# A dilated unit behind every fifth other unit instead of every fourth, always first of the two in its visit

## What was changed

A D unit is put behind the F unit whose number is in `place`. Before, set m had its twelve behind F units 2, 6, 10, ..., 46 of slot 9 + m (counted from 0). Now it has them behind the last F unit of slot 8 + m and behind F units 4, 9, ..., 54 of slot 9 + m. The stream positions of D units were odd and even in turn; now all are even, so each is the first unit of its pair. Everything that is placed by these positions moves along (the bias table's exponential 8 units ahead of a set, a set's loads 2 units behind the last unit of the set before, and its closing steps 3, 4 and 6 units behind).

```diff
-        LEAD, STEP = 2, 4
+        LEAD, STEP = -1, 5
         place = {slot_fend[8 + m] + LEAD + STEP * i for m in range(8) for i in range(NDIL)}
         assert len(place) == ND and max(place) < NF - 8
```

## The program it belongs to

```python
# forgetting attention, 8 heads of 64: causal over the whole sequence
s = einsum('bhqd,bhkd->bhqk', qi, k) * scale + ci[..., :, None] - c[..., None, :]
s = where(key_pos[None, :] <= q_pos[:, None], s, -inf)
o_fox = softmax(s) @ v

# dilated attention, 8 heads: three branches (window, dilation) = (128, 1), (512, 4), (2048, 16)
s = einsum('bhrnqd,bhrnkd->bhrnqk', qs, kk) * Dh ** -0.5 + bias_of_distance
e = exp(where(band, s, -inf) - m)
out, lse = (e / e.sum(-1)) @ vv, m + log(e.sum(-1))
o_dil = sum over branches of softmax(lse) * out
x = x + rmsnorm(concat(o_fox, o_dil) @ w_out)
```

## Baseline

| | |
|---|---|
| median of 3 runs | 2654.8 us (2649.58 to 2776.04) |
| the profiled execution | 2652.64 us |
| its span, slowest core | 2651.0 us |
| spans of the 8 cores | 2627.8 to 2651.0 us |
| PE busy | 2265.7 us (85%) |
| ACT busy | 1582.2 us (60%) |
| DVE busy | 1086.2 us (41%) |
| share of PE in the chain that ended last | 65% |
| ACT exponential of a whole unit (L1014) | 960 times, 1025 ns |

### Its profile

One profiled execution on the slowest core, in us unless ns is written; L12 is line 12 of the kernel. 1 busy time (PEld: TensorE's weight loads), 2 busy tenths in 40 slices (PEclk: granted clock), 3 DMA queues, 4 the chain that ended last, 5 costly groups with the idle time before them and its releaser, 6 DMA issues.

```text
span 2651.0 us, 57045 instructions; the slowest of 8 cores (2627.8 to 2651.0 us)
## 1 busy us (share of the span) xinstructions
PE 2265.7 (85%) x20500; PEld 1153.5 (44%) x20500; DVE 1086.2 (41%) x1537; ACT 1582.2 (60%) x2147; POOL 384.2 (14%) x252
## 2 busy tenths in 40 slices
PE   4999969999999999888888888887448979979896
PEld 1344424555555555555445455444214434334342
DVE  3334321343333433455445445446353443543522
ACT  2321127688888888777777777878436436446411
POOL 3441011221222122112112111100000000000000
PEclk9999978999999999999999999999768999989998
DMA  9962060244345555354332231213302343343453
GB/s 201 185 112 62 27 128 34 51 88 77 70 71 96 93 94 100 68 95 64 79 77 48 51 88 18 62 44 120 123 0 78 106 157 102 104 163 102 126 167 115
DMA packets 180508, 241.61 MB, mean 91 GB/s; under 512 B 47632, under 2 KB 127888, under 8 KB 179344
## 3 DMA queue, kind: packets, MB, share of 16 engines
q1 hardware_dynamic: 107088, 155.62, 19.1%
q0 software_dynamic: 47808, 76.06, 18.3%
q10 hardware_dynamic: 25344, 6.29, 1.1%
HBM read 261.22 MB, written 63.73 MB: 123 GB/s over the span
## 4 chain that ended last, share of the span: by engine, by line
PE 65%; ACT 11%; DVE 9%; issue 8%; DMA 4%; SPq 1%; POOL 1%; DVEq 0%; ACTq 0%; POOLq 0%
PE psall L781 9%; PE psall L864 8%; PE psall L901 7%; PE psall L909 7%; ACT arena L1014 6%; PE psall L670 5%; PE psall L1548 5%; PE psall L1573 5%; PE psall L1559 4%; PE psall L677 4%; PE psall L1491 2%; DMA DV_s<-arena 2%; PE psall L786 1%; DVE arena L1762 1%; ACT arena L1611 1%
## 5 line engine op out<-in xcount | busy, mean ns | idle before, releaser
L1014 ACT ACTIVATE arena<-psall 128x1024 bf16<-128x1024 f32 x960 | 933.1, 1025 | 190.8 <-PE psall L781 185.3
L864 PEld LDWEIGHTS psall<-arena 128*128 128x128 bf16 x8256 | 369.1, 99 | 220.6 <-issue 55.0
L781 PE MATMUL psall<-arena 64*128 64x512 bf16 (+3 forms) x2112 | 379.7, 385 | 91.5 <-ACT arena L1014 76.8
L864 PE MATMUL psall<-arena 128*128 128x65 bf16 x8256 | 404.7, 195 | 25.1 <-DVE arena L1225 20.5
L901 PE MATMUL psall<-arena 128*128 128x512 bf16 x960 | 288.5, 387 | 22.0 <-DVE arena L1368 15.4
L909 PE MATMUL psall<-arena 128*128 128x512 bf16 x960 | 282.1, 382 | 0.5 <-DVE arena L1266 0.5
L1429 POOL TENSOR_TENSOR arena<-arena 128x4096 bf16<-128x4096 bf16 x30 | 210.3, 7009 | 204.9 <-PE psall L879 186.9
L670 PE MATMUL psall<-arena 128*128 128x512 bf16 (+1 forms) x800 | 181.6, 387 | 33.7 <-ACT arena L935 30.1
L1548 PE MATMUL psall<-arena 128*128 128x512 bf16 x704 | 180.1, 402 | 30.8 <-DMA arena<-Wg_b 18.6
L781 PEld LDWEIGHTS psall<-arena 64*128 64x128 bf16 x2112 | 103.3, 94 | 222.1 <-issue 192.8
L1559 PE MATMUL psall<-arena 128*128 128x512 bf16 x704 | 172.0, 388 | 1.5 <-DVE arena L1839 1.5
(11 more groups left out here) (178 smaller groups left out, 2664.1 us busy)
## 6 DMA issues: line engine op xcount, KB each, us to landing
arena<-xT POOLq DMA_DIRECT2D x42, 1024.0 KB, 11.0
arena<-Wg_b SPq DMA_DIRECT2D x88, 256.0 KB, 2.6
arena<-Wu_b SPq DMA_DIRECT2D x88, 256.0 KB, 2.6
arena<-Wd_b SPq DMA_DIRECT2D x176, 128.0 KB, 2.1
CAP_s<-arena SPq DMA_DIRECT2D x56, 260.0 KB, 3.7
arena<-w SPq DMA_DIRECT2D x4, 2048.0 KB, 18.6
arena<-DV_s SPq DMA_DIRECT2D x16, 512.0 KB, 6.5
arena<-x_own SPq DMA_DIRECT2D x16, 512.0 KB, 7.1
```

What stands on the lines that cost most here:

```text
L781: mm = e.matmul(S_ps[u % 2][:, 512 * hh + c0:512 * (hh + 1)], KX[s % 2][rows, hp, 128 * kt:128 * (kt + 1)], q, start=True, stop=(s >= 2))
L864: mm = e.matmul(O_ps[:, 512 * hh + 65 * t:512 * hh + 65 * (t + 1)], PT[n % 4][:, 512 * hh + 128 * t:512 * hh + 128 * (t + 1)], VX[s % 2][: ...
L1014: e.activation(out=PT[n % 4], in_=S_ps[u % 2], func=AF.Exp).then_inc(a_exp, 1)
```

## Expected

The prediction took TensorE to bound the kernel, busy 262.78 of 300 us. Its terms, -6 spacing, +3 bank, +9 boundary and +2 value loads, summed to +8 us, giving 2661 us with a range of 2644 to 2677.

## Measured

Slower: a run takes 4.0% more time than it did.

The kernel after takes 2760.45 us in the median of 5 runs, against 2654.8 us before: slower, at a ratio of 1.0395 with a 95% interval of 1.0353 to 1.0437. The profiled execution has a span of 2752.0 us, 101.0 us more than before.

The account below looks back on a forecast made before the run.

Parts of the forecast that it names:

- their places move, so the time can change by waits alone: Whole change: no work is added or removed and all 96 dilated units stay, so only waits can alter the time.
- The bank term: Projection after first-half dilated values: where it wants their bank it waits for VectorE's gather, about 1.1 us a time; +3 us.
- The spacing term: TensorE's 60.6 us of waits for ScalarE's exponentials: dilated units farther apart could take away about a tenth; -6 us.
- The boundary term: Between sets of twelve: bias table's exponential comes 11 units earlier against its load; ScalarE waits 4 us, three boundaries; +9 us.
- The value loads: Value loads between sets: about 11.6 us available against a median landing of 6.7 us, but one took 21.3 us; +2 us.
- The strongest way to a slower end: Loads of all seven boundaries come late by 8 us, giving about 2710 us; over 2% slower had chance 0.03.

## Afterwards

### Why the prediction was wrong

It said 2661 us (2644 to 2677), no difference beyond 2%. The time was 2760.45 us, 4% slower. The main cause is that the new places of the dilated units make VectorE late for TensorE, in two ways. First, TensorE's next projection step more often needs the PSUM bank of the dilated values that it has just computed, and must wait until VectorE has gathered them. Second, VectorE's multiply by the bias factors now starts inside GpSimd's long squares and stands until they end. Behind such waits TensorE's clock falls as well. With both ways undone (squares in eight pieces, dilated values one unit later) the kernel took 2688.15 us: 72 of the 106 us are theirs, with the clock that goes with them.

- **The step that failed first: "their places move, so the time can change by waits alone", counted in three terms.** Which instructions of two engines meet was not asked, and got no term. GpSimd squares a block for 7.01 us, twice in each slot of the stream. In the kernel before, the twelve dilated units of a set stood within the first 46 other units of a slot, and no bias multiply of VectorE started inside any of 13 squares; the nearest came 1.08 us ahead and 0.65 us behind. Spread over the whole slot at a period of six units, six multiplies started 0.4 us into the squares and took 7.69 instead of 1.22 us, and one addition took 7.54 instead of 0.70 us. TensorE then waited up to 3.5 us a time for VectorE's next operation. With the squares issued in eight pieces, the longest multiply was 2.12 us and the time 2727.36 us: 33 us of the loss.
- **The bank term, +3 us, had the right mechanism and the wrong size.** It said that dilated values in the first half of a visit (TensorE's step over two units of the stream) make the next projection wait for VectorE's gather. They do, but with the values one unit later the time was 2713.21 us, 47 us less. The waits for the gather were 53.9 us, not 17.5 as in the kernel before and not the 2.1 us from which the term was made: those two waits belong to a small sum of the forgetting gate (L1368), and the row was misread as the gather. The places had also changed: in the schedule a projection takes the bank straight after the dilated values for 32 units of 96, where it was 9.
- **The spacing term, -6 us, did not come.** TensorE's waits for ScalarE's exponentials L1014 rose from 70.1 to 79.3 us over all its lines (60.6 to 77.2 us on the one line that the term was taken from). The spacing itself is not shown to be the reason: with the same spacing and the dilated units second in the pair they were 53.9 us.
- **The boundary term, +9 us, was near, partly by luck.** ScalarE was forecast to wait 4 us for the bias table at three boundaries, 12 us; it waited 7.9 us in three waits. Without these waits the ratio stayed at 1.0131, but the middle stage was 10.8 us shorter, about the forecast price. The time of a unit in the sum, 300/259 = 1.16 us, counts all of ScalarE's instructions; 222 of them are exponentials of a unit, so a unit took 1.35 us, and by the sum's own way ScalarE would have waited about 6 us each time. The value loads made no wait, where 2 us had been added.
- **The clock was in no term.** TensorE was busy 38.9 us longer in the middle stage for nearly the same matmuls, at a granted clock of 0.95 in place of 0.98. After a stretch in which it was busy 6.62 of 10 us, its granted clock was 0.66 in the next 10; with the squares in pieces both stretches had 1.00. A wait of 3.5 us is thus worth more than 3.5 us. Of the 38.9 us, the squares in pieces gave back 6, the later values 20 and both together 25 (medians of six cores).
- **The strongest way to a slower end was not the one that came.** Late loads at all seven boundaries were to give about 2710 us; only the bias table came late, at three.

Left open: 33 us with both ways undone. With the bias table's wait taken out too, the middle stage was still 24 us longer than before. Waits of 21.1 us (1.4 before) behind VectorE's evacuation L1375 are a candidate, and the later values may have brought them in. The clock from 1050 to 1850 us was 0.94, against 0.97 in the kernel before, and no run isolates what lowers it.

### What to carry to other kernels

When only places in a schedule move, list the long instructions of every other engine and ask which instructions will now start inside them; a VectorE operation with two SBUF inputs beside a GpSimd operation is the first pair to look at. Cut a long GpSimd operation into pieces (here 33 us of 2760), or place it where VectorE reads PSUM and only one SBUF input (here 0.69 us beside the squares, as ever). Price a wait by the new order of the work, not by how often its line waited in the old one, check that the line is the one you mean, and add the clock that TensorE loses after it.

### What the runs showed of the hardware

- A VectorE operation that is held off by GpSimd shows as busy, not as idle: 7.69 us for one that takes 1.22. A maximum far above the median of a line, or a mean of 1626 against a median of 1224 ns, is the sign.
- The hold ends between two GpSimd instructions: with the squares in eight pieces, VectorE's longest multiply was 2.12 us, not 7.69. The pieces cost GpSimd more, 426.5 us busy in all against 387.0, and the kernel was 33 us faster even so.
- A wait on another engine can cost TensorE clock as well: busy 6.62 of 10 us, with a wait of 3.55 us that ended just behind them, it had a granted clock of 0.66 in the next 10; busy 8.68 of 10 us at the same place, it had 1.00.
- An order of the work can keep clear of such a hold by 0.65 us, as the multiplies of the kernel before do, and a change of places in TensorE's stream takes that away.
